# Thirteen feed-forward projections as 2x2 block products of seven, kept in their PSUM banks

### Which function is being tuned?

```python
def block_out(x, o_attn, c, w_out, ln1_g, ln1_b, w_up, w_down, ln2_g, ln2_b):
    ...
    z = jnp.einsum('nte,ed->ntd', mixed, w_out)
    h = layer_norm(DN_ALPHA * x + z, ln1_g, ln1_b)
    f = jnp.einsum('ntf,fd->ntd', jnp.square(jax.nn.relu(jnp.einsum('ntd,df->ntf', h, w_up))), w_down)
    return layer_norm(DN_ALPHA * h + f, ln2_g, ln2_b)
```

### Which lines change?

In the up projections of blocks 1 to 6 and the down projections of blocks 0 to 6, 2 x 2 blocks of the weight are multiplied by 2 x 2 blocks of the activations with seven block products in place of eight. Activations are cut into two halves of 516 rows (`H2`), each in two PSUM banks of 258 columns (`PT`). An up unit is 256 output channels against 2048 inputs, a product of it 2 x 8 matmuls; a down unit is 256 output channels against 1024 hidden channels, a product of it 2 x 4 matmuls. A projection is 4 up units or 8 down units: 448 matmuls of 258 columns. Sums and differences of weight blocks (bf16) are made on GpSimd (`swp`) and VectorE (`swd`), those of the activations on VectorE (`hth` for `h`, once, `T` for each block of `hidden`). The products 1, 6, 7 and 4 of a unit accumulate in the same pair of banks without being cleared; after products 1, 5 and 6 of an up unit ScalarE copies the partial chain out, and in a down unit VectorE adds the partial chain to `acc` after each of the seven products. The weight ring has 7 buffers through most of the part. One quarter of `h` is saved to HBM and loaded again for block 7. Operations on PSUM are 128 x 516 where they were 128 x 344.

```diff
+def ff_slot(k):
+    if k < 8:
+        return (12, 13, 3, 10, 11, 0, 1, 2)[k]
+    if k < 112:
+        return (9, 4, 5, 3, 0, 1, 2)[(k - 8) % 7]
+    return (10, 11, 12, 13, 16, 17, 2, 9, 4, 5, 3, 0, 1, 6, 7, 8)[k - 112]
...
+UPO = (1, 5, 6, 3, 7, 2, 4)
...
+    def down(b, lead):
+        for u in range(8):
+            order = [(u, m) for m in UPO]
+            if u == 7:
+                order = order[:4]
+            for v, m in order:
+                pe("P", "D", b, v, m)
+                if (v, m) == (0, 1) and b:
+                    steps.append(("T", b, 3, 4))
+                if m == 6:
+                    sums("swd", "D", b, v, (3,))
+                if m == 4 and v + 4 < 8:
+                    sums("swp", "D", b, v + 4, (1, 2, 4))
+            if b == 0 and 2 <= u < 6:
+                steps.append(("hth", (4, 4, 1, 1)[u - 2], u % 2))
+            if b < 6 and u == 5:
+                sums("swp", "U", b + 1, 0, (1, 2, 4, 3))
+        for m in (7, 2, 4):
+            if m != 2:
+                lead()
+            pe("P", "D", b, 7, m)
...
+    def weight_sum(eng, who, ph, b, u, n):
...
+        out, x, y, op = {1: (s1, a21, a22, ALU.add), 2: (s2, s1, a11, ALU.subtract),
+                         4: (s4, a12, s2, ALU.subtract), 3: (a21, a11, a21, ALU.subtract)}[n]
...
+            elif kind == "P":
+                ph, blk, u, m = key
+                nc_ = 8 if ph == "U" else 4
...
+                w = {1: a11, 2: a12, 3: s4, 4: a22, 5: s1, 6: s2, 7: a21}[m].rearrange("p (c n) -> p c n", c=nc_)
+                b0 = {1: 2 * (u % 2), 6: 2 * (u % 2), 7: 2 * (u % 2), 4: 2 * (u % 2), 2: 4, 5: 6, 3: 6}[m]
+                for p in range(2):
+                    take(b0 + p)
+                    lo = p * PT
+                    for c in range(nc_):
...
+                        mm = pe.h.matmul(psum[:, b0 + p, 0:PT], w[:, c, :], x[:, lo:lo + PT],
+                                         start=(c == 0 and m in (1, 2, 5)), stop=(c == nc_ - 1),
+                                         skip_group_check=m in (3, 4, 6, 7))
+                mm.then_inc(*M.up("pr", *key))
...
+            elif kind == "P" and key[0] == "U":
+                if m in (1, 5, 6):
+                    act.wait_ge("pr", *key)
+                    act.h.copy(out=two(sb[{1: 0, 5: 1, 6: 2}[m]]), in_=pp).then_inc(*M.up("cp", *key))
...
+                a = two(acc[:, dc, h0:h0 + H2])
+                dve.wait_ge("pr", *key)
...
+                if blk == 0 and m in (1, 4, 5, 6):
...
+                    op = dve.h.scalar_tensor_tensor(out=a, in0=a, scalar=lnA[:, 0, dc:dc + 1], in1=pp, op0=ALU.mult,
+                                                    op1=ALU.add)
+                elif blk == 1 and m in (1, 4, 5, 6):
+                    op = dve.h.scalar_tensor_tensor(out=a, in0=pp, scalar=lnA[:, 1, dc:dc + 1], in1=a, op0=ALU.add,
+                                                    op1=ALU.add)
+                else:
+                    op = dve.h.tensor_tensor(out=a, in0=pp, in1=a, op=ALU.add)
+                op.then_inc(*M.up("rd", *key))
```

More of the change, by code:

```diff
@@ L33 @@
 WO_SLOT = [8, 9, 12, 13, 3, 0, 1, 2, 10, 11, 6, 7, 4, 5, 14, 15]
-RING = WO_SLOT[:14] + [16, 17]
+H2 = NT // 2
+PT = H2 // 2
+UPO = (1, 5, 6, 3, 7, 2, 4)
 class Marks:
@@ L141, with ff_free @@
 TL = [(0, 392), (392, 344), (736, 184), (920, 112)]
+def ff_slot(k):
[4 more added lines that the diff above has]
+    return (10, 11, 12, 13, 16, 17, 2, 9, 4, 5, 3, 0, 1, 6, 7, 8)[k - 112]
+def ff_free(k):
+    if k < 11:
+        return ("out", 2, (2, 3, 4, 8, 9, 5, 6, 7, 1, 12, 13)[k])
+    if 112 <= k < 118:
+        return ("P", "U", 6, 3, 4)
+    if k >= 125:
+        return ("P", "D", 6, 7, 4)
+    j = max(j for j in range(k) if ff_slot(j) == ff_slot(k))
+    b, i = j // 16, j % 16
+    if j < 8:
+        return ("up", 0, j, 2)
+    if i < 8:
+        return ("P", "U", b, i // 2, 4 if i % 2 else 2)
+    return ("P", "D", b, i - 8, 4)
 def norm_order(t):
@@ L157, in back_order @@
     xr_next, ff_next = [4], [0]
+    gone = set()
     def xr_load():
@@ L162, in xr_load, with pe @@
             xr_next[0] += 1
[L164 to L168, removed]
+    def pe(*step):
+        steps.append(step)
+        gone.add(step)
+        while ff_next[0] < 128 and ff_free(ff_next[0]) in gone:
+            steps.append(("ff", ff_next[0]))
+            ff_next[0] += 1
     def drain(n):
@@ L172, in drain, with sums @@
             steps.append(todo.pop(0))
+    def sums(engine, ph, b, u, ns):
+        steps.extend([(engine, ph, b, u, n) for n in ns])
     for dc in range(16):
-        steps.append(("out", 0, dc))
+        pe("out", 0, dc)
         if dc % 2 == 1:
@@ L180, in back_order @@
             if 0 <= dc < 16:
-                steps.append(("out", t, dc))
+                pe("out", t, dc)
                 if dc % 2 == 1:
                     xr_load()
-                if t == 2 and dc < 14:
-                    ff_load()
         if st == 0:
@@ L194, in back_order @@
             drain(3)
[L195 to L212, removed]
+    for t in range(3):
+        for fc in range(8):
+            pe("up", 0, fc, t)
+            if t == 0 and fc == 3:
+                steps.append(("stat", 2))
+                todo += norm_order(2)
+            drain(4 if t == 0 else 3)
+            if t == 2:
+                if fc % 2:
+                    steps.extend([("T", 0, fc // 2, n) for n in (3, 1, 2, 4)])
+                if fc < 4:
+                    sums("swp", "D", 0, fc, (1, 2, 4))
+                if fc == 4:
+                    steps.extend([("hth", 3, 0), ("hth", 3, 1)])
+                if fc == 6:
+                    steps.extend([("hth", 2, 0), ("hth", 2, 1)])
+        if t == 1:
+            drain(99)
+            steps.append(("hsave",))
@@ new lines, in up @@
+    def up(b, first):
+        for u in range(4):
+            for m in UPO:
+                if (u, m) in first:
+                    continue
+                pe("P", "U", b, u, m)
+                if m == 3:
+                    if u < 3:
+                        sums("swd", "U", b, u + 1, (1, 2))
+                elif m == 7:
+                    if u < 3:
+                        sums("swd", "U", b, u + 1, (4, 3))
+                    if u == 3:
+                        sums("swp", "D", b, 2, (1, 2, 4))
+                elif m == 1 and u == 3:
+                    sums("swp", "D", b, 0, (1, 2, 4))
+                    sums("swp", "D", b, 1, (1, 2, 4))
+                elif m == 2 and u == 3:
+                    steps.append(("T", b, 3, 3))
+                elif m == 4:
+                    if u < 3:
+                        steps.extend([("T", b, u, n) for n in (3, 1, 2, 4)])
+                    else:
+                        sums("swp", "D", b, 3, (1, 2, 4))
+                        steps.extend([("T", b, 3, 1), ("T", b, 3, 2)])
@@ L213, in back_order @@
         if 2 <= b <= 5:
             steps.append(("copy", b + 2, b))
[L215 to L218, removed]
+    for b in range(7):
+        if b:
+            up(b, ((0, 1), (0, 5)))
+        ahead = [("P", "U", b + 1, 0, 1), ("P", "U", b + 1, 0, 5)] if b < 6 else [("up", 7, 0, 0), ("up", 7, 1, 0)]
+        if b == 6:
+            steps.append(("hload",))
+        down(b, lambda: pe(*ahead.pop(0)))
@@ L270, in back_banks @@
         if s[0] in ("out", "up", "dn"):
-            wide = s[0] != "out" and s[1] < 7 and s[:2] != ("up", 0)
-            bank[s] = i % (8 if wide else 6)
+            bank[s] = i % 6
             i += 1
@@ L392, in _build @@
     assert so[0] <= SM + 8000, so[0] - SM
-    banks = [nc.alloc_psum_tensor("ps%d" % i, [128, 512], F32).ap() for i in range(8)]
+    psum = nc.alloc_psum_tensor("ps", [128, 8, 512], F32).ap()
+    banks = [psum[:, i, :] for i in range(8)]
     slots = at("slots", SL, [128, 6, 16, 128], BF16)
@@ L433, in _build @@
     hidden = at("hidden", XC, [128, 8, NT], BF16)
+    hT2 = at("hT2", XO + 16512, [128, 8, H2], BF16)
+    hT3 = at("hT3", XO + 24768, [128, 8, H2], BF16)
+    hT4 = at("hT4", CV + 25152, [128, 8, H2], BF16)
+    dT2 = at("dT2", CV + 512, [128, 4, H2], BF16)
+    dT3 = at("dT3", CV + 4640, [128, 4, H2], BF16)
+    dT4 = at("dT4", TMP, [128, 4, H2], BF16)
+    sb = [at("sb%d" % i, TMP + 4128 + i * 2080, [128, H2], F32) for i in range(3)]
+    usum = [[at("usum%d_%d" % (i, j), CV + 8768 + i * 6144 + j * 2048, [128, 1024], BF16) for j in range(3)]
+            for i in range(2)]
+    dsum = [[at("dsum%d_%d" % (i, j), CV + 8768 + i * 3072 + j * 1024, [128, 512], BF16) for j in range(3)]
+            for i in range(4)]
     FB = front_banks()
@@ L1109, in mixed, with two @@
         return oA[:, e, :] if e < 8 else cB[:, e - 8, :]
+    def two(ap):
+        return ap.rearrange("p (a n) -> p a n", a=2)
     def tile_of(b, t):
@@ L1127, in _build, with parts, sum_bufs, sum_by @@
             RLN[s[1:]] = 3 + len(RLN) % 3
-    def ff_last(k):
-        b, i = k // 16, k % 16
```

(159 more changed lines are left out.)

54 lines of the change are left out of this document (40 added, 14 removed).

### Where does the old version spend its time?

The page is one execution under the profiler, slowest core; times in us unless marked ns, Lnnn a source line. Parts: engine busy times, 40 slices in busy tenths (PEclk is TensorE's granted clock), DMA queues, the critical chain, the costliest instruction groups (busy, mean ns, idle before and its releaser), DMA issues.

```text
span 1615.2 us, 29869 instructions; the slowest of 8 cores (1608.1 to 1615.2 us)
## 1 busy us (share of the span) xinstructions
PE 1542.7 (96%) x11288; PEld 1054.5 (65%) x11316; DVE 780.3 (48%) x1110; ACT 495.2 (31%) x1086; POOL 214.9 (13%) x326
## 2 busy tenths in 40 slices
PE   3899999999979999999999999999999999999996
PEld 1566556887647666666666666666666666665675
DVE  0499999899646548643304204014023032042874
ACT  0001222432757624371130230320410401302566
POOL 2010000000021135401000000000000000000342
PEclk9999999999989999999999999999999999999998
DMA  9696784466499866828444455465474474441122
GB/s 137 110 144 108 148 162 99 99 119 118 67 161 166 160 134 132 157 45 131 75 79 79 73 98 105 79 105 94 78 130 79 71 127 77 80 73 33 46 87 82
DMA packets 85933, 167.35 MB, mean 104 GB/s; under 512 B 26096, under 2 KB 56208, under 8 KB 85280
## 3 DMA queue, kind: packets, MB, share of 16 engines
q0 software_dynamic: 47504, 114.54, 45.1%
q1 hardware_dynamic: 38288, 50.89, 12.6%
HBM read 258.67 MB, written 38.06 MB: 184 GB/s over the span
## 4 chain that ended last, share of the span: by engine, by line
PE 89%; DMA 4%; ACT 3%; issue 2%; DVE 1%; POOL 1%; DVEq 0%; ACTq 0%; another core or an unknown queue 0%; POOLq 0%; SPq 0%
PE ps L1195 60%; PE ps L623 24%; DMA slots<-winP 3%; DMA v<-vscr 1%; PE ps L715 1%; PE ps L754 1%; ACT acc L1318 1%; DVE acc L1384 1%; PE ps L721 1%; PE ps L741 1%; PE ps L775 0%; PE ps L750 0%; ACT cB L818 0%; DVE acc L1365 0%; PE ps L1240 0%
## 5 line engine op out<-in xcount | busy, mean ns | idle before, releaser
L1195 PE MATMUL ps<-hidden,pc 128*128 128x344 bf16 (+3 forms) x3200 | 455.4, 304 | 6.6 <-ACT hidden L1307 6.6
L1195 PEld LDWEIGHTS ps<-hidden,pc 128*128 128x128 bf16 x3200 | 307.4, 98 | 152.1 <-issue 7.6
L1384 DVE TENSOR_TENSOR acc<-ps,acc 128x344 f32<-128x344 f32 (+3 forms) x304 | 150.8, 497 | 475.5 <-PE ps L1195 475.4
L1195 PE MATMUL ps<-oA,pc 128*128 128x344 bf16 (+3 forms) x1984 | 321.7, 305 | 4.3 <-ACT cB L1296 2.3
L1195 PE MATMUL ps<-cB,pc 128*128 128x344 bf16 (+3 forms) x1984 | 321.3, 305 | 0.0
L1303 ACT ACTIVATE ln_g<-ps 128x344 f32<-128x344 f32 (+3 forms) x200 | 88.6, 443 | 607.0 <-PE ps L1195 606.6
L952 DVE SCALAR_TENSOR_TENSOR cacc<-u_ext,pch_s,cacc 128x1062 f32<-128x1062 bf16 x210 | 264.6, 1317 | 1.0
L1195 PEld LDWEIGHTS ps<-oA,pc 128*128 128x128 bf16 x1984 | 190.7, 98 | 96.8 <-issue 5.7
L1195 PEld LDWEIGHTS ps<-cB,pc 128*128 128x128 bf16 x1984 | 190.7, 98 | 90.9
L623 PE MATMUL ps<-xo_s,slots 128*128 128x344 bf16 (+2 forms) x1440 | 216.7, 313 | 4.6 <-DMA slots<-winP 4.6
L623 PEld LDWEIGHTS ps<-xo_s,slots 128*128 128x128 bf16 x1440 | 141.4, 98 | 79.7 <-issue 5.4
(11 more groups left out here) (123 smaller groups left out, 1085.0 us busy)
## 6 DMA issues: line engine op xcount, KB each, us to landing
pc<-wupP POOLq DMA_DIRECT2D x64, 512.0 KB, 5.2
pc<-wdnP POOLq DMA_DIRECT2D x64, 512.0 KB, 5.2
slots<-winP POOLq DMA_DIRECT2D x38, 512.0 KB, 11.0
xr<-xTP SPq DMA_DIRECT2D x24, 344.0 KB, 8.6
pc<-woutP POOLq DMA_DIRECT2D x16, 512.0 KB, 17.8
ks<-ck SPq DMA_DIRECT2D x8, 1020.0 KB, 12.4
vs<-cv SPq DMA_DIRECT2D x8, 1020.0 KB, 17.0
xo_s<-xo POOLq DMA_DIRECT2D x8, 532.0 KB, 25.3
```

The source lines that it names most:

```text
L1195: mm = pe.h.matmul(out, l, r, start=(i == 0), stop=(i == n - 1))
L1384: dve.h.tensor_tensor(out=a, in0=p, in1=a, op=ALU.add).then_inc(*M.up("acc", *step))
```

### What were the times without the change?

| | |
|---|---|
| time, median of 3 (lowest to highest) | 1617.43 us (1617.19 to 1618.28) |
| span of the profiled execution, slowest core | 1615.2 us |
| spans of the 8 cores | 1608.1 to 1615.2 us |
| TensorE matmul busy | 1542.7 us, 96% |
| VectorE busy | 780.3 us, 48% |
| ScalarE busy | 495.2 us, 31% |
| GpSimd busy | 214.9 us, 13% |
| TensorE share of the chain that ended last | 89%, of it 60% at the feed-forward and output products |
| mean granted TensorE clock, 8 cores | 0.985 to 0.991 of full |

### What was predicted before the run?

TensorE was taken to bound the kernel: 78 us less of matmuls against 42 us of stalls and additions gave 36 us less, so 1580 us, 8 times in 10 between 1552 and 1612 us; faster 0.89.

### Faster or slower?

The edit cost 2.0% of the run time.

The changed kernel took 1653.8 us, median of 4 runs, where the kernel before took 1617.9 us beside it: a ratio of 1.0204, 95% interval 1.017 to 1.0237, so it is slower by 1.7 to 2.4%. One of the four runs, at 1718.15 us with the clock of one half of the chip at 0.93, is left out of the ratio. The profiled execution has a span of 1651.3 us on its slowest core.

A forecast was written before the change was run, and what follows sets the result against it.

The forecast's parts named there:

- The matmuls: Thirteen projections: 5824 matmuls of 258 columns at 0.111 us, 648 us for 726 us before, weight loads still hidden.
- The wait per down unit: Down units: TensorE stalls an estimated 0.5 us per unit on VectorE's reads between chained products, 28 us over 56 units.
- VectorE's load: Down units: about 0.70 us per read of 516 columns, VectorE busy for some 5.3 of 6.2 us per unit.
- GpSimd's sums have slack: Sums of weight blocks on GpSimd: claimed to have slack, with no time added for them.
- Starts of the down projections: Changes between up and down, where the last hidden chunk is awaited: some 8 us more in all.
- Block 0: Its sums of h on VectorE: claimed to add some 6 us.
- The smaller ring: Weight ring with fewer buffers: claimed to have slack, no time added.
- The other side, as named: Down units: GpSimd's sums slow VectorE's reads, some 1.3 us per product, ending at about 1637 us; slower given 0.08.
- The gain in matmuls: Thirteen projections: 78 us less on the path, 648 us of matmuls in place of 726 us.
- the 42 us: Total forecast loss: 28 us of down-unit stalls, some 6 us in block 0, some 8 us between up and down.

### Why was the prediction wrong?

The forecast was 1580 us, faster; the kernel took 1653.8 us, slower than 1617.9 us. The main cause: a down unit is seven block products of 8 matmuls, and before three of the seven TensorE waits for VectorE, longer still in the first unit of each down projection and in the seventh. So the seven down projections took 458.8 us in place of 392.0, while the six up projections saved 40 us. Interleaving two down units and making their weight differences earlier, with the same work on every engine, took the kernel from 1653.8 to 1577.6 us; the earlier differences alone took it to 1618.6 us.

- **The matmuls.** The forecast was 0.111 us for a matmul of 258 columns with its weight load hidden. Right: 0.110 us, 49.3 us for the 448 of a projection where 384 of 344 columns took 56.0 us. The up projections reached exactly that.
- **The wait per down unit.** This is the step that failed. The forecast estimated 0.5 us for each of 56 units, 28 us in all. A regular unit measured 1.13 us. The larger part, 0.67 us, is the wait before product 7, the third on its pair of banks. I had counted its weight difference (0.42 us) only as load on VectorE, which had room for it; but it stood in VectorE's order behind the read of product 6, the product before it on these banks, so TensorE waited for the read and for the difference in a row. With that operation alone made one unit ahead a unit took 6.85 us in place of 7.29 and the kernel 1618.6 us, 35 us less. The other part is twice 0.23 us, for the read of a chain alone. I had put the path from one product of a chain to the next at 0.89 us of matmuls and about 1.0 us for run-out, read and semaphores. The 1.0 us measured 1.11: 0.16 us of run-out, 0.11 us until the read starts, 0.70 us of reading and 0.14 us until the next product starts. With 0.88 us of matmuls that is 1.99 us, where the two products that TensorE has to do take 1.76 us.
- **VectorE's load.** The forecast of 0.70 us for a read was right (0.695 us), and 5.3 us of work in a unit of 6.2 us is indeed bearable: interleaved, the units after the first took 6.16 to 6.44 us in blocks 1 to 6, with VectorE busy 45 of 53 us. An engine at 85% was hardly a limit, and an engine at 70% (45 of 63.8 us) held the kernel up, because of the order in which its results came.
- **"GpSimd's sums have slack".** Wrong in effect, and the term stood at nothing. The sums come in time, as no wait of TensorE names one, but they hold up some of VectorE's bf16 differences meanwhile: 0.42 us becomes up to 2.3 us. The delays fall into the first units and the seventh. In the regular unit VectorE's difference also met a sum, but kept its 0.42 us, and the sum took 1.27 us in place of 1.15. The Trainium skill, "SBUF — State Buffer", section "Who interferes with whom", says that a VectorE operation with two inputs in SBUF and a GpSimd operation that reads SBUF contend for a port that one of them holds exclusively, and that one with at most one input in SBUF, outside VectorE's two-port modes, doesn't contend. The trace agrees on both: the stretched differences have both inputs in SBUF, and the reads, one input in PSUM, took 695 ns with GpSimd's sums and without. With those sums left out one run took 1605.7 us, 48 us less; its seven down projections took 415.4 us in place of 458.8 and the up projection of block 0 59.6 us in place of 63.3. That difference can't be added to the 76 us of the interleaving, since both shorten the same units: the first unit of the down projection of block 3 fell from 11.4 us to 7.8 us without the sums and to 9.2 us interleaved, the seventh from 9.4 us to 7.6 and to 6.2 us.
- **Starts of the down projections.** The forecast gave 8 us in all for the changes between up and down. The first units of the seven down projections together took 27 us more than regular ones. In blocks 1 to 6 such a unit took 9.1 to 11.4 us against 7.3 us: it waits for the last differences of `hidden`, prolonged beside GpSimd's sums. In the block looked at closely, block 3, TensorE did 1.75 us of matmuls in 4.5 us, and then ran for about 4 us at a granted clock of 0.57; 22 matmuls took 4.0 us there, where 0.110 us each would be 2.4 us. The Trainium skill, "TensorE: Matmul & The Clock Gate", Part 1, gives 1.2 GHz for the idle state and 2.4 GHz for the busy one; the mean of 0.57 fits a stretch almost wholly at the lower one. In the same block's down projection with GpSimd's sums left out the clock stayed at 1.00.
- **Block 0.** The forecast was 6 us more there. Its down projection took 77.3 us, 13.5 us more than that of block 3. Two large sums of `h` (1.2 us each) stood ahead of the differences of `hidden` for which TensorE waited 3.5 us at its start. Four more operations of that size stand between reads on VectorE: three of them took 2.62, 2.62 and 3.55 us beside sums of GpSimd, and one 1.23 us while GpSimd made none. Without GpSimd's sums each took 1.23 us and the projection 65.3 us. Interleaved, with the sums, the projection still took 70.1 us: two of these operations took 3.60 and 3.14 us in a row there, and TensorE waited 5.6 us for the read behind them.
- **The smaller ring.** It had slack, as forecast: no wait of TensorE in the down projections names a weight transfer.
- **The other side, as named.** The forecast gave 1637 us if GpSimd slowed VectorE's reads to 1.3 us a product. The time did go that way and further, but the reads never slowed. What GpSimd slowed were the differences.

The gain in matmuls came out a little larger than forecast: 13 x (56.0 - 49.3) = 87 us for 78. The forecast's 648 us for the 5824 new matmuls was itself added up wrong, as 5824 x 0.111 is 646; the rest is that a projection took 49.3 us for the forecast's 49.9, and 56.0 for its 55.8. The loss came out at almost three times the 42 us: the down projections together took 458.8 us where 7 x 49.3 = 345 us would be their matmuls alone, 114 us more, and the up projection of block 0 took 4 us more. Of the 114 us the first units hold 35 us, the seventh units 26 us and the other 42 units 52 us.

What stays open: how much of the 114 us each cause alone makes isn't exact, because a wait shortened in one place moves another. What the runs give is that the down projections kept 70 us over their matmuls with GpSimd's sums left out (415.4 us, one run), and 43 us with the units interleaved (387.9 us); no run had both.

### What carries over to other kernels?

When work on one engine becomes cheaper by making another read between its steps, write the loop out: last matmul, start of read, read, next matmul. Compare it with what the first engine has to do meanwhile, and put every helper operation where it stands in the in-order queue of its engine, not only into that engine's load. If the loop is longer than the work between, first move helper operations out of it, then interleave a second independent chain. And on VectorE and GpSimd ask for each operation whether both inputs are in SBUF.

### What did the runs show of the hardware?

- From a matmul group's modelled end to the start of the read on VectorE passed 0.11 us, and from the end of the read to the next dependent matmul 0.14 us.
- A bf16 128x516 difference on VectorE with both inputs in SBUF took 0.42 us, and up to 2.3 us beside sums on GpSimd (over 1 us in 33 of the 112 differences of `hidden`). A f32 add of the same width from PSUM stayed at 0.695 us.
- Matmuls of 258 columns followed each other at 0.110 us with a new weight load for each, whose row shows 98 ns, without a visible loss.
